# Second block's query, key, value, low-rank and recurrent pair projections as three rounded products of one split input

## The diff under test

- The window stage splits h once, into a high part (over the place of the residual x) and a low part (over h itself), and the products of queries, keys, values and low-rank parts become three rounded products each. Their weights come in ten chunks of 256 columns with two buffers; GpSimd splits them. The first two chunks are loaded, and the first one split, in the last stage of the first block. Sines are computed after the first two tiles were moved, not at the start.
- The high part of h is stored to memory and loaded again during the window attention; at the end of that stage the first pair's three projections run (before: the low-rank products).
- The pairs' weights have two buffers instead of four, and GpSimd splits each tile. The number of pieces and their places in a pair stay; a piece is three products.
- The recurrent output goes to memory pair by pair and comes back in the branches, which now begin with both halves of the first gates; the gates use the split h that is there, and the residual x has a place of its own.

```diff
+class PairWeights:
+    def load(self, sp, n):
+        p, i = divmod(n, 3)
+        c = O_RWKV + J_ORDER[i] * D + p * P
+        sp.dma_start(self.value[n % 2][:], self.w_in[:, :, c:c + P]).then_inc(self.here[n % 2], 16)
+    def split(self, pool, n):
+        s = n % 2
+        pool.wait_ge(self.here[s], 16 * (n // 2 + 1))
+        self.nc.gpsimd.tensor_copy(self.high[s][:], self.value[s][:]).then_inc(self.rounded, 1)
+        pool.wait_ge(self.rounded, n + 1)
+        self.nc.gpsimd.tensor_tensor(self.low[s][:], self.value[s][:], self.high[s][:], ALU.subtract).then_inc(self.ready, 1)
+    def products(self, k, n, half):
+        t = slice(half * HALF, (half + 1) * HALF)
+        return [((self.high[n % 2][:, c, :], self.low[n % 2][:, c, :]), (k.h_high[:, c, t], k.h_low[:, c, t])) for c in range(KT)]
...
@@ windows
             def project(i):
-                c = i // 4
-                if i % 4 == 0:
-                    pe.wait_ge(W.loaded[c], 16)
+                c = i // 2
+                if i % 2 == 0:
+                    pe.wait_ge(w_split, c)
                 for half in range(2):
                     g = 2 * i + half
-                    if g >= 4:
-                        pe.wait_ge(moved, g - 3)
-                    gemm(nc, k.bank(g % 4), [(W.view(c)[:, j, i % 4 * P:(i % 4 + 1) * P], k.ht[:, j, half * HALF:(half + 1) * HALF])
+                    room(g)
+                    gemm(nc, k.bank(g % 4), [(W.parts(c, j, i % 2 * P, i % 2 * P + P), (token_half(high, j, half), token_half(k.h_low, j, half)))
                                              for j in range(KT)]).then_inc(products, 1)
...
         def _(act):
-            sines(act)
+            for j in range(KT):
+                if j % 4 == 0:
+                    act.wait_ge(k.x_away[j // 4], 16)
+                nc.scalar.copy(high[:, j, :], k.ht[:, j, :]).then_inc(h_rounded, 1)
             for i in range(TILES):
...
+                if i == 1:
+                    sines(act)
...
         def _(dve):
+            for j in range(KT):
+                dve.wait_ge(h_rounded, j + 1)
+                nc.vector.tensor_tensor(k.h_low[:, j, :], k.ht[:, j, :], high[:, j, :], ALU.subtract).then_inc(h_split, 1)
             angles(dve)
...
@@ rwkv
                 for i, j in enumerate(J_ORDER):
                     n = 3 * p + i
-                    pe.wait_ge(tile_here[n % R_TILES], 16 * (n // R_TILES + 1))
+                    pe.wait_ge(pairs.ready, n + 1)
                     for half in range(2):
                         bank = front_bank(j, half, p)
-                        for c in range(KT):
-                            mm = nc.tensor.matmul(bank, wr[:, n % R_TILES, c, :], k.ht[:, c, half * HALF:(half + 1) * HALF],
-                                                  start=(c == 0), stop=(c == KT - 1))
+                        for c, product in enumerate(pairs.products(k, n, half)):
+                            mm = split_gemm(nc, bank, [product], first=(c == 0), last=(c == KT - 1))
                             if c == KT - 1:
                                 mm.then_inc(front_done, 1)
                             yield
...
@@ rwkv, GpSimd
+            split(3)
+            split(4)
+            decayed_r(0)
+            for f in range(1, PAIRS):
+                split(3 * f + 2)
+                decayed_r(f)
+                if f + 1 < PAIRS:
+                    split(3 * f + 3)
+                    split(3 * f + 4)
...
@@ branches
-            for c in range(LAST):
+            for half in range(2):
+                gate(0, half)
+            for half in range(2):
+                of_rwkv(0, half)
+                of_attention(0, half)
+            for c in range(1, LAST):
```

More of the change, by code:

```diff
@@ L1120, in first_block @@
             first_layer(k, a, b)
+        window_weights(k, a)
         boundary(k, a, layers[-1], None)
@@ L1267, in _ @@
                         tiles = slice(4 * half, 4 * half + 4)
-                        sp.dma_start(k.x_home_two[:, tiles, :], x[:, tiles, :]).then_inc(k.x_away, 16)
+                        sp.dma_start(k.x_home_two[:, tiles, :], x[:, tiles, :]).then_inc(k.x_away[half], 16)
+                    sp.wait_ge(products, n_out)
+                    for c in range(2):
+                        k.window_w.load(sp, c)
             else:
@@ L1405, in _ @@
                 last.W.split(pool, (C_OUT + 1,), w_rounded, w_split)
+            if not b:
+                pool.wait_ge(products, n_out)
+                k.window_w.split(pool, (0,), w_rounded, w_split, first=1)
+                pool.wait_ge(w_split, 2)
             if mem:
@@ L2291, in _ @@
             sp.wait_ge(scores_done, N)
-            for i in range(2):
-                sp.dma_start(low_weights(i), w_in[:, 4 * i:4 * i + 4, O_LOW:O_LOW + 256]).then_inc(early.low_here, 16)
-            sp.wait_ge(scores_done, 2 * N)
-            for n in range(R_TILES):
-                c = O_RWKV + J_ORDER[n % 3] * D + n // 3 * P
-                sp.dma_start(early.pair_weights[:, n, :, :], w_in[:, :, c:c + P]).then_inc(early.tile_here[n], 16)
+            sp.dma_start(early.h_again[:, 0:6, :], early.h_home[:, 0:6, :]).then_inc(early.h_here[0], 16)
+            sp.wait_ge(scores_done, N + 4)
+            sp.dma_start(early.h_again[:, 6:8, :], early.h_home[:, 6:8, :]).then_inc(early.h_here[1], 16)
+            sp.wait_ge(scores_done, N + 8)
+            early.pairs.load(sp, 0)
+            sp.wait_ge(scores_done, 2 * N)
+            early.pairs.load(sp, 1)
+            sp.wait_ge(early.done, 1)
+            early.pairs.load(sp, 2)
+        @block.gpsimd
+        def _(pool):
+            for n in range(3):
+                if n == 2:
+                    pool.wait_ge(early.done, 1)
+                early.pairs.split(pool, n)
+            pool.wait_ge(early.pairs.ready, 3)
         @block.tensor
@@ L2358, in _ @@
                     do_sum(it - 2)
-            pe.wait_ge(early.low_here, 32)
-            for j in range(2):
-                if j == 0:
+            for i in range(2):
+                pe.wait_ge(early.h_here[i], 16)
+            for n in range(3):
+                pe.wait_ge(early.pairs.ready, n + 1)
+                if n == 0:
+                    pe.wait_ge(exp_done, 2 * N)
+                elif n == 1:
                     pe.wait_ge(moved, before[N])
@@ L2367, in _ @@
                 for h in range(2):
-                    mm = gemm(nc, k.bank(4 + 2 * j + h), [(low_weights(i // 4)[:, i % 4, j * P:(j + 1) * P],
-                                                           k.ht[:, i, h * HALF:(h + 1) * HALF]) for i in range(KT)])
-                mm.then_inc(early.low_done, 1)
+                    mm = gemm(nc, k.bank(early_bank(n, h)), early.pairs.products(k, n, h))
+                mm.then_inc(early.done, 1)
         @block.vector
@@ L2507, in _, with query_tile, key_tile, early_bank @@
             invert(1)
+QUERY_TILES = {(0, 0): 0, (1, 0): 1, (2, 0): 2, (0, 1): 6, (1, 1): 8, (2, 1): 10}
+KEY_TILES = {(0, 0): 3, (1, 0): 4, (2, 0): 5, (0, 1): 7, (1, 1): 9, (2, 1): 11}
+def query_tile(g, p):
+    return QUERY_TILES[g, p]
+def key_tile(g, p):
+    return KEY_TILES[g, p]
+def early_bank(n, half):
+    return 2 + 2 * n + half
+class PairWeights:
+    def __init__(self, k, w_in, at):
+        kb = 1024
+        self.nc, self.w_in = k.nc, w_in
+        self.value = [k.over(f"pair_weights_value_{i}", [P, KT, P], at + 8 * kb * i, F32) for i in range(2)]
+        self.low = [k.over(f"pair_weights_low_{i}", [P, KT, P], at + 8 * kb * i) for i in range(2)]
+        self.high = [k.over(f"pair_weights_high_{i}", [P, KT, P], at + 8 * kb * i + 4 * kb) for i in range(2)]
+        self.here = [k.sem(f"pair_weights_here_{i}") for i in range(2)]
+        self.rounded, self.ready = k.sem("pair_weights_rounded"), k.sem("pair_weights_split")
+    def load(self, sp, n):
[11 more added lines that the diff above has]
+        return [((self.high[n % 2][:, c, :], self.low[n % 2][:, c, :]), (k.h_high[:, c, t], k.h_low[:, c, t])) for c in range(KT)]
+    def sems(self):
+        return self.here + [self.rounded, self.ready]
@@ new lines, with window_weights @@
+W_LOW = 6
+def window_weights(k, a):
+    kb = 1024
+    w_in = a["w_in_2"][0].rearrange("(kt p) c -> p kt c", p=P)
+    k.window_ctx = k.ctx.enter_context(ExitStack())
+    tables = -(-(128 * 3 + 64 + 6 * 64 + 1) * 4 // 32) * 32
+    k.window_weights_at = at = k.two_base + tables + 8 * kb + 8 * kb + 48 * kb + 24 * kb + 8 * kb + 3 * P * 4
+    shape = [P, KT, 256]
+    high = [k.over(f"window_weights_high_{i}", shape, at + 16 * kb * i) for i in range(2)]
+    two = [(k.over(f"window_weights_value_{i}", shape, at + 16 * kb * i + 8 * kb, F32),
+            k.over(f"window_weights_low_{i}", shape, at + 16 * kb * i + 8 * kb)) for i in range(2)]
+    columns = [256 * c for c in range(W_LOW)] + [O_LOW] + [256 * c for c in range(W_LOW, 9)]
+    k.window_w = SplitWeights(k, high, two, "window_w", [w_in[:, :, c:c + 256] for c in columns],
```

(152 more changed lines are left out.)

242 lines of the change are left out of this document (127 added, 115 removed).

## What the kernel has to compute

```python
h = rms_norm(x, norm_mix_pre[l]) * (1.0 + sc1) + sh1
proj = h @ w_in[l]
attn_part = proj[..., :ATTN_QKV_WIDTH]                     # 3 x 768: query, key, value
rwkv_part = token_shift(proj[..., ATTN_QKV_WIDTH:ATTN_QKV_WIDTH + SHIFT_WIDTH], shift_mu[l])
gate_part = proj[..., ATTN_QKV_WIDTH + SHIFT_WIDTH:]
...                                                        # r_r, r_k_, r_v: 3 x 1024; dw, da, dg: 256 (low rank)
o_attn = dilated_attention_mixer(q, k, v, positions)       # 3 groups of windows, joined by a softmax
o_rwkv = rwkv7_mixer(r_r, r_k_, r_v, dw, da, dg, ...)      # recurrence, 16 heads of 64
merged = (jax.nn.sigmoid(g_attn) * (o_attn @ wb[:ATTN_OUT_WIDTH])
          + jax.nn.sigmoid(g_rwkv) * (o_rwkv @ wb[ATTN_OUT_WIDTH:]))
mix_out = merged @ w_out[l]
```

## Where the time went without the edit

| | before |
|---|---|
| time, median of 3 runs | 4192.06 us (4188.4 to 4196.23) |
| span of the profiled execution | 4187.6 us |
| TensorE (PE) busy | 3870.9 us, 92% |
| VectorE (DVE) busy | 1687.7 us, 40% |
| ScalarE (ACT) busy | 1144.7 us, 27% |
| GpSimd (POOL) busy | 523.2 us, 12% |
| DMA | 204.56 MB, mean 49 GB/s |

### One profiled run, no edit

The page is one execution under the profiler, slowest core; times in us unless marked ns, Lnnn a source line. Parts: engine busy times, 40 slices in busy tenths (PEclk is TensorE's granted clock), DMA queues, the critical chain, the costliest instruction groups (busy, mean ns, idle before and its releaser), DMA issues. The chain is left out here.

```text
span 4187.6 us, 65351 instructions
## 1 busy us (share of the span) xinstructions
PE 3870.9 (92%) x28534; PEld 2693.2 (64%) x28534; DVE 1687.7 (40%) x2984; ACT 1144.7 (27%) x2189; POOL 523.2 (12%) x164
## 2 busy tenths in 40 slices
PE   7899989998998899899899999998799989999998
PEld 5665567976564688348645555555466547887876
DVE  6645545446555345221834444444301143232233
ACT  1436332014544311002633333333200121011011
POOL 2110013211100130000000000000211012223221
PEclk9999899999998899999999999999899999999999
DMA  4122001221120120100100000000111211111112
GB/s 158 41 79 68 31 31 51 82 91 61 31 78 21 41 101 41 72 30 1 31 30 18 18 21 20 18 8 22 50 39 43 91 51 41 51 47 44 50 41 111
DMA packets 178860, 204.56 MB, mean 49 GB/s; under 512 B 20430, under 2 KB 156176, under 8 KB 176280
## 3 DMA queue, kind: packets, MB, share of 16 engines
q1 hardware_dynamic: 178584, 200.50, 14.5%
HBM read 178.41 MB, written 22.08 MB: 48 GB/s over the span
## 5 line engine op out<-in xcount | busy, mean ns | idle before, releaser
L2910 PE MATMUL banks<-h_channel_major,pair_weights_early 128*128 128x512 f32 x768 | 390.2, 623 | 1.9 <-PEq L75 1.9
L208 PE MATMUL banks<-h_high,weights_high 128*128 128x512 f32 x608 | 242.3, 399 | 8.1 <-PEq L820 5.1
L208 PE MATMUL banks<-h_high,weights_low 128*128 128x512 f32 x608 | 239.8, 394 | 0.0
L193 POOL CAST weights_high<-weights_value 128x2048 fp32r<-128x2048 f32 x34 | 66.6, 1958 | 1295.2 <-DMA weights_value<-in_w_in_dram 692.2
L208 PE MATMUL banks<-ffn_in_high,ffn_weights_high 128*128 128x512 f32 x512 | 204.1, 399 | 14.4 <-PEq L75 14.4
L208 PE MATMUL banks<-ffn_in_high,ffn_weights_low 128*128 128x512 f32 x512 | 203.1, 397 | 0.0
L208 PE MATMUL banks<-ffn_in_low,ffn_weights_high 128*128 128x512 f32 x512 | 203.0, 397 | 0.0
L208 PE MATMUL banks<-ffn_weights_high,hidden_high 128*128 128x512 f32 x512 | 199.5, 390 | 3.1 <-ACT hidden_value L3957 3.1
L208 PE MATMUL banks<-ffn_weights_low,hidden_high 128*128 128x512 f32 x512 | 199.2, 389 | 0.0
L208 PE MATMUL banks<-ffn_weights_high,hidden_low 128*128 128x512 f32 x512 | 199.2, 389 | 0.0
L2910 PEld LDWEIGHTS banks<-h_channel_major,pair_weights_early 128*128 128x128 f32 x768 | 128.7, 189 | 103.2 <-issue 90.9
(11 more groups left out here) (459 smaller groups left out, 8408.1 us busy)
## 6 DMA issues: line engine op xcount, KB each, us to landing
ffn_weights_value<-in_w_ff_dram SPq DMA_DIRECT2D x32, 1024.0 KB, 5.2
weights_value<-in_w_in_dram SPq DMA_DIRECT2D x24, 1024.0 KB, 5.1
attention_scratch<-in_ada_w_dram SPq DMA_DIRECT2D x12, 1024.0 KB, 5.2
pair_weights_early<-in_w_in_dram SPq DMA_DIRECT2D x24, 512.0 KB, 4.0
weights_value<-in_w_out_dram SPq DMA_DIRECT2D x8, 1024.0 KB, 5.1
x_waiting_two<-x_residual SPq DMA_DIRECT2D x4, 2048.0 KB, 6.6
window_weights<-in_w_in_dram SPq DMA_DIRECT2D x4, 2048.0 KB
gates_value<-in_w_in_dram SPq DMA_DIRECT2D x16, 512.0 KB, 5.1
```

The costliest lines, as they stand in the source:

```text
L193: nc.gpsimd.tensor_copy(high, value).then_inc(rounded, 1)
L208: mm = nc.tensor.matmul(out, x, y, start=(first and i == 0 and j == 0), stop=(last and i == n - 1 and j == 2))
L2910: mm = nc.tensor.matmul(bank, wr[:, n % R_TILES, c, :], k.ht[:, c, half * HALF:(half + 1) * HALF], start=(c == 0), stop=(c == KT - 1))
```

## Measured

Change in run time: -1.6%.

The changed kernel takes 4125.72 us (median of 4 runs, 4116.89 to 4141.52), the kernel before 4190.23 us; the ratio is 0.9843, 95% interval 0.9818 to 0.9869. That is 64.5 us, or 1.6%, faster. Forecast were 4070 us (122 us faster) and a range of 4030 to 4120 us. A change of less than 2% counts as "same", an outcome to which the forecast gave a chance of 0.02.

What follows compares the result with a forecast made beforehand. TensorE was taken to bound every stage touched. Savings of 37 (queries, keys), 19 (values), 6 (low-rank), 50 (pairs) and 10 us (waits) sum to 122 us, giving 4070 us, range 4030 to 4120 us.

Steps and rivals of the forecast that it cites:

- TensorE is the bound of these stages: All stages the change touches: TensorE busy nine tenths in nearly all slices of second-block projections and pairs, so its time moves.
- the saving of 0.19 us a product: Products with 512 columns: 0.88 us in f32 against 0.69 us as three rounded products.
- 43 were forecast: Window stage: 192 query and key products save 37 us, 32 low-rank products, priced like the queries, 6 us.
- Values save 0.10 us a product, 19 us in all: Window stage: 192 value products of 256 columns, 0.46 us each in f32, 0.36 us as three rounded products.
- Of the pairs' 73 us only 50 will come: Recurrent pairs: 384 products save 73 us at 0.19 us each; shorter filler and two-buffer weights leave 50 us.
- the way to a slower kernel that was named: Recurrent pairs: two-buffer weights stall seven pairs some 20 us each, 140 us in all, ending near 4210 us; chance of slower 0.04.
- Of two waits of TensorE, 13.2 us for the first window weights and 11.0 us for the branch weights, 10 us are saved: Window start and branches: both waits go, but new work partly takes their place, so 10 of 24 us are kept.

## Review

### Why the prediction was right in direction and wrong in size

The main cause of the measured outcome (4125.72 us, 64.5 us faster, where 122 us were forecast): the change saves TensorE time in the recurrent pairs (63 us in seven of them) and in the query, key and low-rank products (34 us), and loses part of it, 26 us, in the value products, whose stationary operand (the one that a weight load puts into the array) is read with gaps. With the values read in order, and nothing else changed, the kernel took 4080.42 us in place of 4125.72 us; those 45 us are most of the 56 us by which the forecast of 4070 us missed. They are also what the forecast had wrong for the values: a loss of 26 us in place of a gain of 19.

- **TensorE is the bound of these stages, and three rounded products of 512 columns (a triple) cost less than one in f32: right, with the saving of 0.19 us a product a little too large.** Queries, keys and low-rank parts gained 186.3 + 27.7 - 180.2 = 33.8 us where 43 were forecast. The 0.88 us of an f32 product were read from busy time; from start to start it took 0.86 us, and a triple 0.70 us in this stage. That gives 224 * 0.16 = 36 us, and 1.7 us of rotations came into the stretch from the next one.
- **Values save 0.10 us a product, 19 us in all: wrong, and the step that failed.** The price of 0.36 us a triple came from products whose stationary operand lies in order. The values come in three window groups of 64 triples, which read every token, every fourth and every eighth one. The price held for the first group alone. In the other two it was 0.70 and 0.72 us, against 0.46 us in f32, and the products took 114.2 us where f32 took 88.5 us. With f32 put back for the values alone their products took 88.4 us and the kernel 4106.5 us. The loads show the mechanism: 0.33 us long with gaps and 0.19 us in order, before and after. Before, two loads stood beside two f32 records of 256 columns, which at 0.46 us a product take 0.23 us each, about as long as it takes from one load with gaps to the next (0.23 to 0.24 us); a rounded product with its operand in order needs 0.12 us, so with gaps the load becomes the bound, three times a product instead of twice. The Trainium skill, "SBUF — State Buffer", section "Door 1: The DMA port swizzle", says that SBUF has lines of 16 bytes, that each access that crosses to a new line pays a penalty, and that f32 numbers can be strided by 4 for free. Four-byte numbers four or eight apart cross to a new line each time, and the trace agrees with the penalty, 0.12 us in order and 0.23 to 0.24 us with gaps, but not with the free stride: four apart cost 0.23 us. That the lines are the reason is not shown, since no run read with a smaller gap. The Trainium skill, "TensorE: Matmul & The Clock Gate", section "LDWEIGHTS (loading the stationary operand)", gives the nanoseconds of a load as its columns over 1.2, which for 128 columns is an estimate of 107 ns. Loads in order start 118 ns apart here, and the ones with gaps, at 0.23 and 0.24 us, take over twice the estimate.
- **Of the pairs' 73 us only 50 will come, since shorter filler exposes the dependent steps: wrong for seven pairs, and made up for by the first.** The filler is the next pair's projections, which TensorE puts between the dependent steps of a pair. A pair's pace fell from 102.5 to 92.6 us, 9.9 us for 48 products, which is 0.21 us a product, all of the forecast 0.19. The two weight buffers cost nothing that shows, and the way to a slower kernel that was named, 20 us of stall a pair, did not come about. But the stretch from the first pair's projections to its own products, the low-rank products apart, grew from 62.1 to 73.3 us though its products are cheaper: its projections had been moved into the stage before, and its chain on VectorE and ScalarE then ran with TensorE idle. With two of the three projections put back it took 64.5 us. In sum 63.2 - 11.2 = 52 us, near the 50 by two errors that cancel.
- **Of two waits of TensorE, 13.2 us for the first window weights and 11.0 us for the branch weights, 10 us are saved: wrong.** The wait at the first window product is 14.4 us, not gone. From TensorE's last product to the start of the stage 11.3 us pass, in place of 5.3 us, because the split of the first weights on GpSimd, moved into the stage before, holds that stage's end back until 1683.4 us, while TensorE was done at 1677.1 us; the last 3 us go to the rounding and split of h. (This is read from the trace; no run moved that split.) The wait ahead of the branches fell from 11.0 to 7.0 us, but it lies at the end of the last pair's stretch, which got 1.7 us longer all the same; the branches after it gained 4.8 us, 2.8 of them a wait for a split that is no longer made there. Two costs had not been counted. The first window score waits 5.4 us while ScalarE finishes the low-rank part with a tanh and a sigmoid, and the attention took 4 to 6 us longer in the five profiles with the change, with more waits for the softmax on VectorE (11.0 us against 7.0). The granted clock goes with the smaller part only: at 0.82 the attention took 116.0 us, at 0.86 114.0 us, and 110.1 us at 0.84 before.

With the values in order and two of the first pair's projections put back, both in one kernel, 4069.33 us were measured. That kernel computes the values of other tokens in two groups; it shows what the two losses cost, not a result to use. That it equals the forecast of 4070 us is partly chance, since the pairs gave more than counted and the waits and the queries and keys less. Where the 4 us of the attention that are not the clock come from was not tried.

### What to carry to other kernels

Before a product in f32 is split into three rounded ones, look at how its stationary operand is read: with gaps the distance from load to load doubled here (0.12 to 0.23 us), and a rounded product of 256 columns was too short to hide it. Put the operand in order, or leave that product in f32. What a copy in that order costs was not measured here, and neither was a gapped operand beside 512 columns. Take the price of a product from a row with the same access pattern, not only the same shape. Work moved ahead into the stage before is no gain by itself: the chain that it feeds starts with its own stage, what filled TensorE's waits there is then missing, and a stage ends only when its last engine is done.

### What was not expected of the hardware

- The load of 128 numbers that lie four f32 apart cost as much as of numbers eight apart, within 4%: triples at 0.70 and 0.72 us, twice the 0.36 us in order.
- Filler pieces 20% shorter (0.69 us for three rounded products against 0.86 us in f32, from start to start) let none of the dependent steps show in seven pairs: the pace fell by 9.9 us, more than the 48 * 0.17 = 8 us that the products alone give. What gave the rest was not tried.
- In the first pair's front the granted clock was 0.79, against 0.94 in the kernel before, where projections filled the waits; TensorE was busy 47.7 of 73.3 us there, and 84.1 of 89.8 us before, the low-rank products included.
